# A forgetting-attention kernel on eight cores: value products three turned groups behind, and one exponential moved ahead of a copy

## The chip, the cores and the metric

The kernel runs as one program on the eight cores of one Trainium2 chip. Its time is that of the slowest core, in microseconds of device time (us); several executions are timed and the median is given. Each core works alone on its share: there is no exchange between cores.

## The reference, cut to what matters

One decoder layer, batch 1, 2048 tokens, width 1024, all in float32: a conditioned RMS norm gives h, one projection of h gives queries, keys, values and gates of two attention branches. Branch A is a sliding window of 128 tokens (8 query heads, 2 key heads, sinks). Branch B is the forgetting attention, 8 heads of 64, each causal over all tokens with a bias from the cumulated log of a forget gate:

```
logits = q k^T * scale + cum[q] - cum[k]      (masked where k > q)
p      = softmax(logits);   out = p v
```

Both outputs are multiplied by silu(z), projected, weighted by sigmoid gates and summed, projected once more and added to x; a last RMS norm follows.

## The kernel before

Each core holds two blocks of 128 query tokens (block c and block c + 8). A first stage computes keys and values of all 2048 tokens in 8 pairs of blocks and stores them to device memory. A second stage does everything for the core's own 256 tokens: gate and query projections, 8 window heads (numbers 0 to 7), 8 forgetting heads (8 to 15), output projections, norm. Numbers are split into two parts, called hi (a rounding by a copy on ScalarE) and lo (the difference, by VectorE or GpSimd), whose products are summed.

**The order of the second stage is written by hand.** `second_stage()` (L124) returns one list of steps, and each of the five engines' programs walks this same list and issues what its part of each step is. So the place of a step in the list sets its place in the queue of every engine that takes part. Engines work in order: what waits holds what is behind it. The steps that matter here, for head i:

- `("score", i, c)`, L1276 to L1318, three chunks c of 1024 columns of logits: c = 0 for the first block of queries against half of the keys, c = 1 and 2 for the second block against all. TensorE writes two banks (of four, in turn) with L1314, L1315 and L1317 (the mask, in some); it waits until the exponential of the score two before has read its banks (`s_free`). VectorE takes the maximum: L2010 for c = 0; L2012 for c = 1 and 2, and L2015 joins the two.
- `("exp", i, c)`, ScalarE L1646: the exponential of one chunk to `p`, with its row sum (a read of the accumulator behind it). c = 1 and 2 need the maximum of L2015.
- `("turn_p", i, g)`, six groups g of four 128x128 tiles: TensorE transposes them (L1332) into one of three banks in turn; it first waits (`wait_turn`) until VectorE has read what lay in that bank. ScalarE copies out hi (L1656), VectorE then lo (L2019), which frees the bank. Groups 0 to 3 hold two tiles of chunk 0 and two of chunk 1, so they wait for both exponentials; groups 4 and 5 are of chunk 2. The copies go to a ring of four places, and a copy waits until the value product four groups before has been done.
- `("value", i, g)`, TensorE L1353 (two matmuls, g < 4) or L1357 (four, g = 4 and 5): p^T of the group times v, summed in one bank (VALUE) over the six groups. It needs the lo of its group; g = 0 also waits until the bank has been copied out for the head before (`value_free`).
- `("head_out", i)`, appended by `value()` right behind the product of group 5: ScalarE copies the bank out (L1665, `g_st`), then GpSimd adds and moves rows (L981, L983, L990, `att`).
- `("gate_heads", j)`, in every second iteration: TensorE turns the gates of two finished heads (L1365) into one of the same three banks, VectorE multiplies with `att` (L2052, `az`), which frees the bank, and GpSimd splits (L1006, L1008).
- `("copy_k", h)`, GpSimd L948; `("load_k", h)`, `("load_v", h)`, SP, where `load_v` waits for the last value product of the head two before; `("inverse", i)`, VectorE L2032, L2035 and GpSimd L968; `("split", u)`, the rounding of a weight unit: ScalarE L1427 or L1424, then VectorE and GpSimd L663. In iterations 9 and 10 one unit is rounded and split within the loop.

`turn(i, g)` (L198) appends a `turn_p` and keeps a list `waiting` of groups turned and not yet multiplied; when it holds more than two, the oldest is multiplied. The loop at L204 turns head i and scores head i + 1, for i = 8 to 14:

```
turn 0; exp(i,2); score(i+1,0); turn 1; load_v; exp(i+1,0); score(i+1,1); turn 2; score(i+1,2);
copy_k; gate_heads (i even); turn 3; load_k; inverse; turn 4; exp(i+1,1); turn 5
```

Head 15 comes after the loop (L233 to L254): its six turns have between them `window_products(kt)`, kt = 0 to 3: a sigmoid of the merge gates on ScalarE (`gates`, L1678; the first one behind a table load), twelve matmuls of the first branch's output projection (`y`, L1016 to L1018), and the split of weight unit U_OA + kt + 2, whose rounding on ScalarE waits until the product two units before is done. What is then left in `waiting` is multiplied (L253), and the tail follows: the second branch (`y`, 1), whose last quarter needs `gate_heads` of heads 14 and 15, the merge, the last projection, norm and store.

Of the kernel before, what the change touches and what calls it, by code (L numbers as in the profile page):

```python
# [123 lines left out]
def second_stage():  # L124

    order = []
# [63 lines left out]
    waiting = []  # L190

    def value():
        i, g = waiting.pop(0)
        order.append(("value", i, g))
        if g == 5:
            order.append(("head_out", i))

    def turn(i, g):  # L198
        order.append(("turn_p", i, g))
        waiting.append((i, g))  # L200
        if len(waiting) > 2:
            value()

    for i in range(NH, last):  # L204
        turn(i, 0)
        order.extend([("exp", i, 2), ("score", i + 1, 0)])
        turn(i, 1)
        if i > NH:
            order.append(("load_v", i + 1 - NH))
        order.extend([("exp", i + 1, 0), ("score", i + 1, 1)])  # L210
        turn(i, 2)
        order.append(("score", i + 1, 2))
        if i + 2 <= last:
            order.append(("copy_k", i + 2 - NH))
        if i % 2 == 0:
            order.append(("gate_heads", i // 2 - 1))
        if i == NH + 5:
            order.append(("load_gates",))
        if NH < i <= NH + WD:
            order.append(("round", U_OA + i - NH - 1))  # L220
        turn(i, 3)
        order.extend(([("load_k", i + 3 - NH)] if i + 3 <= last else []) + [("inverse", i)])
        if NH < i <= NH + WD:

            order.append(("split", U_OA + i - NH - 1))
        if i == last - 1:

            order.extend([("fetch", u) for u in LATE_FETCH])
        turn(i, 4)
        order.append(("exp", i + 1, 1))  # L230
        turn(i, 5)

    turn(last, 0)  # L233
# [38 lines left out]

def build(nc, I, out):
    order = second_stage()

    def numbered(*kinds):
# [1902 lines left out]
```

## Time and profile before

| what | us |
|---|---|
| median of 3 runs | 475.66 (475.35 to 516.78) |
| the profiled execution | 476.49 |
| its span, slowest core (core 5) | 474.8 |
| spans of the eight cores | 470.7 to 474.8 |
| TensorE's matmuls busy in the span | 441.4 (93%) |
| median time to landing of a 1 MB load of v | 6.1 |

The time of a run holds a little more than the span, which goes from the first to the last instruction of a core. Times in the rows are us from the start of the span. A line of the timeline is start, length, engine, line, operation, names and shapes; in brackets stands how long its engine idled before it and what released it. Matmuls are pipelined, so their lengths overlap, and the distance between two starts tells more.

### The profile page before, as it was taken

The numbers are of one execution on the slowest core, as the hardware profiler recorded it, in microseconds if no ns is written. First come the engines' busy times: TensorE is split into PE (matmuls) and PEld (weight loads), VectorE is DVE, ScalarE is ACT, GpSimd is POOL, SyncE is SP. The second block draws the span as 40 slices with busy tenths as digits, with TensorE's granted clock in tenths as the row PEclk, the third lists the DMA queues.
The fourth block names the chain that finished last, engine by engine and source line by source line (L and its number), as shares of the span: only waits on it lengthen the run. The fifth ranks groups of instructions, "written<-read, shape, count | busy, mean of one in ns | idle before, by whom it ended". The sixth has DMA issues, their size and how long they took to land.

```text
span 474.8 us, 7866 instructions; the slowest of 8 cores (470.7 to 474.8 us)
## 1 busy us (share of the span) xinstructions
PE 441.4 (93%) x2834; PEld 384.9 (81%) x2834; DVE 324.5 (68%) x606; ACT 254.1 (54%) x467; POOL 166.1 (35%) x189
## 2 busy tenths in 40 slices
PE   3399999999999999999999999999999999999993
PEld 0298899999999999999877788877767677787882
DVE  1897629767676767644498555767679988746956
ACT  3577643433333333331764667767578767784532
POOL 3255522000000000020265845657455755357450
PEclk9999999999999999999999999999999999999998
DMA  7989494477966575433665453877974666828802
GB/s 205 318 305 308 145 278 119 103 203 245 288 165 220 139 220 157 110 90 90 193 206 150 146 162 135 221 224 252 279 273 179 215 230 230 305 76 268 277 1 88
DMA packets 48031, 92.77 MB, mean 195 GB/s; under 512 B 5285, under 2 KB 32357, under 8 KB 44646
## 3 DMA queue, kind: packets, MB, share of 16 engines
q1 hardware_dynamic: 47994, 92.27, 62.9%
q8 instruction: 23, 0.38, 0.3%
q14 instruction: 14, 0.11, 0.1%
HBM read 72.19 MB, written 20.07 MB: 194 GB/s over the span
## 4 chain that ended last, share of the span: by engine, by line
PE 61%; DVE 10%; DMA 10%; ACT 7%; issue 5%; POOL 4%; SPq 1%; DVEq 0%; ACTq 0%; POOLq 0%
PE ps L1016 11%; PE ps L1017 10%; PE ps L1018 10%; PE ps L1054 5%; PE ps L1055 5%; PE ps L1056 5%; DMA ada_a<-in_ada_t 4%; DMA ada_b<-in_ada_t 4%; PE ps L1332 4%; PE ps L1314 3%; PE ps L1353 2%; PE ps L1315 2%; DMA xt<-in_x_t 2%; PE ps L1357 2%; ACT wd_hi L1424 2%
## 5 line engine op out<-in xcount | busy, mean ns | idle before, releaser
L663 POOL TENSOR_TENSOR wd_lo<-raw,wd_hi 128x512 fp32r<-128x512 f32 (+1 forms) x39 | 56.0, 1437 | 198.5 <-ACT wd_hi L1424 181.1
L1016 PE MATMUL ps<-wd_hi,h_own 128*128 128x512 f32 (+1 forms) x144 | 56.4, 392 | 1.5 <-DVE wd_lo L663 1.1
L1018 PE MATMUL ps<-wd_hi,h_own 128*128 128x512 f32 (+1 forms) x144 | 54.9, 381 | 0.0
L1017 PE MATMUL ps<-wd_lo,h_own 128*128 128x512 f32 (+1 forms) x144 | 54.7, 380 | 0.0
L1424 ACT ACTIVATE wd_hi<-raw 128x512 fp32r<-128x512 f32 x64 | 38.8, 629 | 18.2 <-PE ps L1018 16.8
L663 DVE TENSOR_TENSOR wd_lo<-raw,wd_hi 128x512 fp32r<-128x512 f32 (+1 forms) x38 | 29.7, 783 | 22.4 <-ACT wd_hi L1424 15.6
L1476 ACT ACTIVATE k_hi<-ps 128x512 fp32r<-128x512 f32 x16 | 9.3, 596 | 56.7 <-PE ps L1056 56.7
L2019 DVE TENSOR_TENSOR h_own<-ps,h_own 128x512 fp32r<-128x512 f32 x48 | 32.7, 684 | 8.7 <-ACT h_own L1656 8.2
L1332 PEld LDWEIGHTS ps<-ident,p 128*128 128x128 f32 x224 | 26.4, 140 | 13.3 <-DVE h_own L2019 3.5
L1656 ACT ACTIVATE h_own<-ps 128x512 fp32r<-128x512 f32 x48 | 28.8, 600 | 15.4 <-PE ps L1332 15.4
L1332 PE MATMUL ps<-ident,p 128*128 128x128 f32 x224 | 34.2, 275 | 2.7 <-ACT p L1646 2.1
L1016 PE MATMUL ps<-wv_hi,h_odd 128*128 128x264 f32 (+1 forms) x128 | 36.3, 284 | 0.0
L1017 PE MATMUL ps<-wv_lo,h_odd 128*128 128x264 f32 (+1 forms) x128 | 36.2, 283 | 0.0
L1018 PE MATMUL ps<-wv_hi,h_odd 128*128 128x264 f32 (+1 forms) x128 | 36.1, 282 | 0.0
L1782 DVE TENSOR_TENSOR k_lo<-ps,k_hi 128x512 fp32r<-128x512 f32 x16 | 10.9, 689 | 34.6 <-ACT k_hi L1476 34.6
L1016 PEld LDWEIGHTS ps<-wd_hi,h_own 128*128 128x128 f32 x144 | 27.1, 188 | 6.8 <-DVE wd_lo L663 1.1
L1018 PEld LDWEIGHTS ps<-wd_hi,h_own 128*128 128x128 f32 x144 | 27.0, 188 | 5.5
L1017 PEld LDWEIGHTS ps<-wd_lo,h_own 128*128 128x128 f32 x144 | 27.2, 189 | 4.2
L1646 ACT ACTIVATE p<-ps,neg_m 128x1024 f32<-128x1024 f32 x24 | 26.8, 1115 | 3.2 <-DVE neg_m L2010 2.8
L1054 PE MATMUL ps<-h_even,wk_hi 128*128 128x256 f32 x96 | 27.4, 285 | 0.0
L1016 PE MATMUL ps<-wv_hi,h_even 128*128 128x256 f32 (+1 forms) x96 | 27.4, 285 | 0.0
L1054 PE MATMUL ps<-h_odd,wk_hi 128*128 128x256 f32 x96 | 27.3, 285 | 0.0
(311 smaller groups left out, 1365.3 us busy)
## 6 DMA issues: line engine op xcount, KB each, us to landing
raw<-in_w_units SPq DMA_DIRECT2D x52, 512.0 KB, 5.3
xt<-in_x_t SPq DMA_DIRECT2D x8, 1024.0 KB, 9.1
v_parts<-v_st SPq DMA_DIRECT2D x16, 512.0 KB, 5.0
kA<-k_parts SPq DMA_DIRECT2D x8, 1024.0 KB
v<-v_parts SPq DMA_DIRECT2D x8, 1024.0 KB, 6.1
ada_b<-in_ada_t SPq DMA_DIRECT2D x8, 512.0 KB, 16.8
k_parts<-k_hi SPq DMA_DIRECT2D x64, 64.0 KB, 2.5
k_parts<-k_lo SPq DMA_DIRECT2D x64, 64.0 KB, 2.4
```

The source lines that it names most:

```text
L663: engine.tensor_tensor(lo[:, cols], raw_of(u)[:, cols], f32(hi[:, cols]), ALU.subtract).then_inc(done, 1)
L1016: nc.tensor.matmul(o, hi, w_hi, start=begin, stop=False)
L1017: nc.tensor.matmul(o, hi, w_lo, start=False, stop=False)
L1018: return nc.tensor.matmul(o, lo, w_hi, start=False, stop=end)
L1054: nc.tensor.matmul(o, wk_hi[:, k, cols], h[:, k, 0:PT_], start=begin, stop=False)
L1055: nc.tensor.matmul(o, wk_hi[:, k, cols], h[:, k, PT_:2 * PT_], start=False, stop=False)
L1056: return nc.tensor.matmul(o, wk_lo[:, k, cols], h[:, k, 0:PT_], start=False, stop=end)
L1332: last = nc.tensor.transpose(ps[:, turn_bank[key], s * P:(s + 1) * P], p[:, i % 2, a:a + P], ident[:])
L1424: nc.scalar.activation(wd_of(0, u)[:, cols], raw_of(u)[:, cols], ACT.Copy).then_inc(tile_hi, 1)
L1646: nc.scalar.activation(p[:, r, c * D:(c + 1) * D], ps[:, bank:bank + 2, :].rearrange("p b c -> p (b c)"), ACT.Exp, bias=neg_m[:, r, blk:bl ...
L1656: nc.scalar.activation(pt_of(n)[:, :, 0, :], ps[:, turn_bank[key], :].rearrange("p (s t) -> p s t", s=4), ACT.Copy).then_inc(turn_act, 1)
L2019: nc.vector.tensor_tensor(pt_of(n)[:, :, 1, :], ps[:, turn_bank[key], :].rearrange("p (s t) -> p s t", s=4), f32(pt_of(n)[:, :, 0, :]), AL ...
```

## The change

`turn()` keeps one more group back: a value product is issued when four groups are waiting, so the product of a group comes three turns behind its own. This holds for all forgetting heads, and after the last turn three groups are left instead of two. With it `head_out` of head i - 1 moves from behind turn 1 to behind turn 2 of iteration i, and `window_products(0)` in head 15 comes ahead of the last value product of head 14. And `("exp", i + 1, 1)` moves from behind turn 4 to ahead of it; as only ScalarE takes part in that step, it changes ScalarE's queue alone, where the exponential now stands ahead of the copy of group 4. The assignment of banks and ring places is computed from the order of turns and is the same.

```diff
--- before.py
+++ after.py
@@ -198,7 +198,7 @@
     def turn(i, g):
         order.append(("turn_p", i, g))
         waiting.append((i, g))
-        if len(waiting) > 2:
+        if len(waiting) > 3:
             value()
 
     for i in range(NH, last):
@@ -226,8 +226,8 @@
         if i == last - 1:
 
             order.extend([("fetch", u) for u in LATE_FETCH])
+        order.append(("exp", i + 1, 1))
         turn(i, 4)
-        order.append(("exp", i + 1, 1))
         turn(i, 5)
 
     turn(last, 0)
```

## Rows read from the trace of the kernel before

The first group has, after the stretch and its length, the busy time (and number) of TensorE's matmuls, its weight loads, VectorE, ScalarE and GpSimd, then the granted clock, the DMA engines' share and GB/s. The second has total, times and longest.

**Rows 1.** Busy time by stretch, two iterations of the forgetting loop
```profile
375.07:384.50 9.43, 9.05 (x56) 6.84 (x55) 7.66 (x12) 6.62 (x13) 5.09 (x8) 1.00 0.54 188
384.50:394.15 9.65, 9.42 (x59) 6.98 (x57) 8.30 (x14) 7.15 (x14) 5.62 (x9) 1.00 0.62 228
```

**Rows 2.** Waits of TensorE's matmuls, 343 to 415 us
```profile
PE ps L1332 <- ACT p L1646: 2.1, 7, 0.4
```

**Rows 3.** Timeline of TensorE in the first forgetting head (start, length)
```profile
348.91 0.71 PE L1353 MATMUL ps<-h_own,v 128*128 128x512 f32 x2
349.70 0.50 PE L1314 MATMUL ps<-kA,qA_fox 128*128 128x512 f32 x1
```

**Rows 4.** Timeline of TensorE, iteration 11
```profile
379.00 0.50 PE L1314 MATMUL ps<-kA,qA_fox 128*128 128x512 f32 x1
...
381.98 0.60 PE L1332 MATMUL ps<-ident,p 128*128 128x128 f32 x4
382.45 0.73 PE L1353 MATMUL ps<-h_own,v 128*128 128x512 f32 x2
383.56 0.63 PE L1332 MATMUL ps<-ident,p 128*128 128x128 f32 x4 [0.38 <-ACT p L1646]
383.94 0.72 PE L1357 MATMUL ps<-h_own,v 128*128 128x256 f32 x4
384.50 0.39 PE L1314 MATMUL ps<-kA,qA_fox 128*128 128x512 f32 x1
```

**Rows 5.** Timeline of ScalarE and VectorE, iteration 11
```profile
376.32 1.22 DVE L2010 TENSOR_REDUCE neg_m<-ps 128x1 f32<-128x1024 f32 x1 [0.69 <-PE ps L1315]
...
377.26 0.59 ACT L1665 ACTIVATE g_st<-ps 128x512 f32<-128x512 f32 x1
...
377.73 1.12 ACT L1646 ACTIVATE p<-ps,neg_m 128x1024 f32<-128x1024 f32 x1
...
381.64 0.15 DVE L2015 TENSOR_REDUCE neg_m<-part_max 128x1 f32<-128x2 f32 x1
...
381.72 0.60 ACT L1656 ACTIVATE h_own<-ps 128x512 fp32r<-128x512 f32 x1 [0.30 <-PE ps L1332]
...
382.21 1.11 ACT L1646 ACTIVATE p<-ps,neg_m 128x1024 f32<-128x1024 f32 x1
...
382.58 0.67 DVE L2019 TENSOR_TENSOR h_own<-ps,h_own 128x512 fp32r<-128x512 f32 x1
...
383.31 0.60 ACT L1656 ACTIVATE h_own<-ps 128x512 fp32r<-128x512 f32 x1
...
385.77 1.23 DVE L2010 TENSOR_REDUCE neg_m<-ps 128x1 f32<-128x1024 f32 x1 [0.22 <-PE ps L1315]
```

**Rows 6.** Timeline of all engines, iteration 12, with the gate turning
```profile
386.70 0.59 ACT L1665 ACTIVATE g_st<-ps 128x512 f32<-128x512 f32 x1
...
387.44 0.73 POOL L981 TENSOR_TENSOR g_st<-g_st 128x256 f32<-128x256 f32 x1 [4.07 <-ACT g_st L1665]
...
388.71 0.74 POOL L990 TENSOR_TENSOR att<-g_st,moved 64x256 f32<-64x256 f32 x1
...
391.17 0.42 DVE L2052 TENSOR_TENSOR az<-att,ps 128x256 f32<-128x256 f32 x1
...
391.65 0.66 PE L1332 MATMUL ps<-ident,p 128*128 128x128 f32 x4
```

**Rows 7.** Timeline of all engines, last head and tail
```profile
416.15 1.28 ACT L1678 ACT_TABLE_LOAD   x1
...
417.60 0.62 PE L1353 MATMUL ps<-h_own,v 128*128 128x512 f32 x2
...
418.41 1.04 ACT L1427 ACTIVATE wd_hi<-raw 128x1024 fp32r<-128x1024 f32 x1
...
430.32 0.58 ACT L1665 ACTIVATE g_st<-ps 128x512 f32<-128x512 f32 x1
...
431.05 1.35 POOL L981 TENSOR_TENSOR g_st<-g_st 128x256 f32<-128x256 f32 x1 [2.45 <-ACT g_st L1665]
```

## The prediction

> **What bounds the kernel now.** I read the views in this order: busy time by stage, the waits of the matmul engine, its timeline over one head, then ScalarE, VectorE and GpSimd at the same minutes. In what follows T(h,g) is the turning (`turn_p`, four transposes) of group g of head h, V(h,g) its value product, S(h,c) the score of chunk c; copy is ScalarE's L1656, lo is VectorE's L2019. Heads 8 to 15 are the forgetting heads. An iteration of the loop turns head i and scores head i+1.
>
> [rows 1] show that TensorE is the busiest engine, at a granted clock of 1.00: 9.05 us of 9.43 in iteration 11 (no gate turning) and 9.42 of 9.65 in iteration 12 (with one). But a busy record of pipelined matmuls hides holes, so I go by distances between starts. The wait that comes once a head in the seven iterations [rows 2] is for ScalarE's exponentials: 2.1 us, 7 times. [Rows 4] show one iteration: T takes 0.36, V 0.55 to 0.56 (383.94 to 384.50). V(11,3) starts at 382.45 and not at 381.98 + 0.36 = 382.34, held by its lo. T(12,0), the group of four transposes that mixes chunks 0 and 1 of head 12, could follow at 382.45 + 0.55 = 383.00, and starts at 383.56: it waits for exp(12,1), which [rows 5] show starting at 382.21, right behind the fourth-group copy at 381.72 (pitch 0.49), though the maximum that it needs was there at 381.64 + 0.15 = 381.79. So the path through a head is: S(12,2) at 379.00, maximum, 381.79, (copy), exp, T(12,0), S(13,0), maximum, exp(13,0), S(13,2). The matmuls alone would need 0.78 less (part 4).
>
> **The change, part by part.** No instruction is added or taken away; the order of two things moves.
>
> *1. exp(i+1,1) ahead of the copy of group 4.* It can start at 381.79 + 0.05 = 381.84 (0.05 is the usual distance from one engine's end to the next one's start in [rows 5]), so 0.37 earlier. From its start to T(12,0) it is 1.35 (382.21 to 383.56), so T(12,0) moves from 383.56 to 383.19. What gets late: the copy of group 4, from 381.72 to 381.84 + 1.10 = 382.94 (1.10 is 382.21 to 383.31), and its lo from 382.58 to about 383.6, ending 384.27. Queued behind it on ScalarE: copy 5 from 383.31 to 383.44, and copy(12,0), which needs T(12,0) at 383.19 + 0.66 but finds the engine free only at 383.94.
>
> *2. Value products three behind.* V(i,4) no longer follows T(i+1,0) but T(i+1,1), so the late lo of part 1 is not waited for there. What is waited for next is the bank: three banks turn about, so T(12,1) needs lo(11,4) at 384.27, and comes at 383.19 + 0.94 + 1.05 = 385.18 (0.94: 383.56 to 384.50; 1.05 is the score of chunk 0: what is left of the 3.93 from 375.07, where [rows 1] begin, to 379.00 less 0.95 for the score of chunk 1, two pairs of T and V at 0.91 and the 0.11 that S(12,2) waits). The slack is 0.9, so nothing. V's own wait of 0.11 (382.34 to 382.45) goes, but lies beside the wait of T(12,0): by PE alone that one could start at 382.90.
>
> *3. Back to the next S(i+2,2).* S(13,0) moves from 384.50 to 384.13, and its maximum could start 1.27 later, at 385.40. VectorE now has lo 4, lo 5 and lo(12,0) back to back from 383.6, three times 0.62, so it starts at 385.46 where before it was 385.77: 0.31 of the 0.37 is left. On the other hand exp(12,0) at 377.73 was held by the copy-out of the finished head (L1665 at 377.26), 0.13 later than its maximum (376.32 + 1.22, and 0.06) allowed; with V(i-1,5) a turn later that copy-out falls behind the exponential. So S(13,2) comes 0.44 earlier. PE by itself would arrive at 384.13 + 3.82 = 387.95, just at that time (388.00). **A plain iteration gains 0.44.**
>
> *4. Iterations with a gate turning (8, 10, 12, 14).* VectorE's az needs att of head i-1 from GpSimd. V(i-1,5) and so the copy-out move a turn back: it was at 386.70, and is now behind exp(13,0) and copy(12,2), at about 388.3, and GpSimd's three steps (386.70 to 388.71 + 0.74: 2.75 in all) end at 391.1 [rows 6]. Its maximum lets az go at 388.00 + 2.8 = 390.8, so az waits 0.35 and ends at 391.6, as before; T(12,5) needs its bank and starts at 391.65, also as before. Behind that V is immediate and T(13,0) comes at 391.65 + 0.36 + 0.55 = 392.56 (before 393.21). With S(12,2) already 0.44 early, this part gives 0.22, and the stretch to S(14,2) 0.13 more. **A gate iteration gains 0.35.** In iteration 8 att is of a window head and long ready, az is not late, and the same walk gives 0.65.
>
> *5. What the first iteration gives away.* V(8,0) lay at 348.91 inside a wait: S(9,2) at 349.70 was held by exp(9,0) [rows 3]. It leaves that hole without anything taking its place, S(9,2) stays, and the value product is paid at the end: three instead of two follow the last window product. Cost 0.55.
>
> Sum up to T(15,0): 0.65 (8), 0.44 (9), 0.35 (10), 0.44 (11), 0.35 (12), 0.44 (13), 0.22 (14): 2.9 us. Iterations 9 and 10 carry a weight split too; they are bounded by no gain and by 0.78, all that a plain iteration idles (0.56, 0.11, and 0.11 at S(12,2)); I take 0.44 and 0.35, the nearest iterations in kind.
>
> *6. A new wait in head 15.* Now V(14,5) and the copy-out of head 14 stand behind the first window product, and on ScalarE behind the sigmoid of the gates and the rounding of the next weight unit. V(15,0) overwrites that bank: it waits for the copy-out. [Rows 7] give it: table load 416.15, then sigmoid, then rounding at 418.41 (1.04; with the usual overlap the next could start 0.95 later). Without the copy-out in front (0.48 of ScalarE) the row moves up by 0.4 beside the 2.9: rounding at 418.0 in the old clock. It also needs the first window product done, 417.60 plus 0.25. So copy-out at 418.95, done 419.55, V(15,0) at 419.6. PE is at V(15,0) at 417.60 + 0.55 + 0.36 = 418.51. **It idles 1.1 us**, bounds 0.9 (rounding as soon as the product is out) and 1.5 (the ScalarE row doesn't move up). Queued behind it are all window products; their weights are ready (rounding and lo are bound by PE, not the other way about), so nothing eats the wait.
>
> *7. The tail.* After the last value product come copy-out (430.32), GpSimd, az, and the last y products: one chain, so what V(15,5) gains the end gains. Loads: `load_v` and the late weight loads wait for value products that come some 0.9 later in their head; in the median such a load lands in 6.1 us (the table of the time before), and it is used a whole head of 9.4 us later, so SP's queue costs nothing: its next entries, the loads of K, wait for a later score anyway. GpSimd's key copy comes 1.6 later in its head, 1.2 before its score.
>
> Sum: -2.9 + 1.1 + 0.55 = -1.25 us. The profiled execution took 476.49 with a span of 474.8: it would be 475.2 and 473.6. The median of the three runs is 475.66, so 0.83 below the profiled one; I give **474.4 us**.
>
> **Rivals.**
> *A, the end is free.* If the copy-out of head 14 meets an idle ScalarE, the 1.1 isn't paid: 475.66 - 2.35 = 473.3. For it: ScalarE has idle time in that stretch. Against it: the order on ScalarE is written, and the rounding ahead of it needs the window product.
> *B, the head loop gains nothing, slower.* Place: T(i+1,1) in all seven iterations, which needs lo(i,4), now 1.0 later. It has 0.9 of slack; if VectorE takes lo 4 behind something else (inverse, or a maximum that came forward) and it is over 0.9 late plus the 0.4 gained, the wait of T(i+1,0) has merely moved one step. Then parts 5 and 6 stand alone: +1.65, 477.3. It turns slower than before once the loop gains less than 1.65, so under 0.24 an iteration. For it: VectorE is busy 7.66 to 8.30 of 9.4 to 9.65 [rows 1]. Against: in the walk the slack holds in each kind of iteration.
> *C, att is late.* GpSimd's first step takes 0.73 in the loop [rows 6], but 1.35 in the tail [rows 7]. If the shifted copy-out met such a step in iterations 10, 12 and 14, az and T(i,5) would be 0.6 to 1.5 later each; at 1.5 that is 4.5, and the time 475.66 - 1.25 + 4.5 = 478.9.
> The Trainium skill (SBUF — State Buffer, section "Who interferes with whom") speaks to C: a VectorE instruction with two operands in SBUF and a GpSimd one that reads SBUF exclude one another. By that rule the loop is safe, as the lo and the maxima there read the bank, and only the weight splits of iterations 9 and 10 could collide.
> *D, too little to see.* Stalls merely trade places: 475.7.
>
> **Chances.** Forecast 0.55 (own range 473.5 to 475.3), A 0.15, B 0.16 (475.7 to 477.3), C 0.05, D 0.09. The bounds of the terms are: loop 0 to 5.5 (seven times 0.78), wait none to 1.5. The low end, 472.6, is A with 0.1 more in each iteration; the high end, 476.9, leaves out C and the last of B. A measurement of this kernel tells about 2%, 9.5 us, and no case reaches it: faster 0.01, same 0.97, slower 0.02.
>
> **What would show it.** Right: exp(i+1,1) starts within 0.1 of its maximum; T(i+1,0) no longer waits more than 0.3; a plain iteration takes 9.0 and a gate one 9.3; an idle matmul engine for about 1.1 ahead of V(15,0) with ScalarE's L1665 as releaser; three value products before y of the second branch. Wrong: T(i+1,1) waiting for L2019 (B), az waiting for L990 by over 0.5 (C), or no wait ahead of V(15,0) (A).

## The result, and the profile after

The changed kernel takes 473.85 us (median of 9 runs) against 475.56 for the kernel before (9 runs): ratio 0.997, 95% interval 0.9957 to 0.9982. That is 1.4 us less, between 0.9 and 2.0; the forecast was 1.25 us less. Ratios, here and below, are of fast runs alone, while the medians are of all runs, some of which are slow on a few cores at a lower granted clock (514.64 us here, four cores at 0.82 to 0.85), so a difference of medians (1.7 us here) is not the measured gain. The change is clear of noise, and well inside the 2% below which the prediction called no difference. The profiled execution has a span of 472.1 us, on core 1, against 474.8 on core 5.

A span is 470 us long and cores differ by several us before the loop is reached: S(9,2) starts at 349.70 in the profile before and at 348.21 after, though nothing ahead of it was changed, and over the eight cores it lies between 345.6 and 349.7 in the one profile and between 344.6 and 348.2 in the other. So 1.49 of the 2.7 us between the two spans are not the change's. From S(9,2) on, distances inside one core tell more. They repeat within 0.08 us on all eight cores (bold: where the forecast missed):

| stretch | before | predicted | after |
|---|---|---|---|
| iteration 8, S(9,2) to S(10,2) | 9.66 | 9.01 | 8.94 |
| iteration 9 (weight split) | 9.44 | 9.00 | **9.86** |
| iteration 10 (gate, weight split) | 10.20 | 9.85 | 9.91 |
| iteration 11 | 9.44 | 9.00 | 8.95 |
| iteration 12 (gate) | 9.65 | 9.30 | 9.25 |
| iteration 13 | 9.44 | 9.00 | 8.87 |
| S(15,2) to T(15,0) | 4.78 | 4.56 | 4.54 |
| T(15,0) to the second window product | 6.65 | 7.75 | 7.73 |
| from there to y of the second branch | 11.08 | 11.63 | 11.56 |
| from there to its last quarter | 6.75 | 6.75 | **6.31** |
| sum | 87.09 | 85.85 | 85.92 |

The sum is 1.17 us shorter, and behind it the two profiles are alike again (38.01 and 37.97 us to the end). Busy time by stretch, iterations 9, 11 and 12 of the changed kernel (columns as in [rows 1]):

```profile
357.15:367.01 9.86, 9.10 (x57) 6.81 (x55) 9.61 (x14) 7.96 (x15) 6.17 (x8) 1.00 0.55 215
...
376.92:385.87 8.95, 8.83 (x55) 6.99 (x55) 8.41 (x13) 7.20 (x14) 4.45 (x7) 1.00 0.65 236
385.87:395.12 9.25, 8.97 (x58) 7.15 (x57) 8.25 (x14) 7.25 (x14) 5.58 (x9) 1.00 0.66 232
```

Iterations 11 and 12 answer to [rows 1]: the same TensorE work in less time. In iteration 9 VectorE is busy 9.61 us of 9.86: that is the line to explain. TensorE's waits of the whole stretch:

```profile
PE ps L1314 <- ACT p L1646: 1.6, 3, 0.6
PE ps L1353 <- ACT g_st L1665: 0.8, 1, 0.8
PE ps L1332 <- DVE az L2052: 0.8, 3, 0.3
...
PE ps L1016 <- POOL az_lo L1008: 0.4, 1, 0.4
```

The wait of L1332 for ScalarE of [rows 2] is gone from the list. In its place stand three waits of scores for exponentials (S(9,2), from whose hole V(8,0) has gone, and S(11,2) and S(12,2), at the end of the two iterations with a weight split), one of a value product for the copy-out (L1665), and the turnings that wait for az.

Iteration 11, which answers to [rows 4] and [rows 5]:

```profile
376.92 0.50 PE L1314 MATMUL ps<-kA,qA_fox 128*128 128x512 f32 x1 [0.43 <-ACT p L1646]
...
379.56 0.16 DVE L2015 TENSOR_REDUCE neg_m<-part_max 128x1 f32<-128x2 f32 x1
...
379.75 1.12 ACT L1646 ACTIVATE p<-ps,neg_m 128x1024 f32<-128x1024 f32 x1 [0.41 <-DVE neg_m L2015]
...
380.23 0.86 DVE L2032 TENSOR_TENSOR den<-den 128x1 f32<-128x1 f32 x1
...
380.85 1.56 ACT L1656 ACTIVATE h_own<-ps 128x512 fp32r<-128x512 f32 x3
...
381.10 0.63 PE L1332 MATMUL ps<-ident,p 128*128 128x128 f32 x4
...
381.48 1.89 DVE L2019 TENSOR_TENSOR h_own<-ps,h_own 128x512 fp32r<-128x512 f32 x3 [0.19 <-ACT h_own L1656]
...
382.02 0.40 PE L1314 MATMUL ps<-kA,qA_fox 128*128 128x512 f32 x1
```

exp(12,1) starts 0.03 behind its maximum (379.56 + 0.16 = 379.72, and 379.75) with no copy in between; the three copies of groups 4, 5 and (12,0) follow it in one piece from 380.85, and the three lo in one piece from 381.48. T(12,0) is 4.18 behind S(12,2), where it was 4.56: 0.38 gained, 0.37 predicted. S(13,2), which ends the iteration, comes 0.49 earlier in all (8.95 behind S(12,2), where it was 9.44). The line of den (a sum of VectorE in `inverse`) is for later.

The gate turning, iteration 12, which answers to [rows 6]:

```profile
388.15 0.72 POOL L990 TENSOR_TENSOR att<-g_st,moved 64x256 f32<-64x256 f32 x1
...
388.96 0.42 DVE L2052 TENSOR_TENSOR az<-att,ps 128x256 f32<-128x256 f32 x1 [0.38 <-POOL att L990]
...
389.44 0.65 PE L1332 MATMUL ps<-ident,p 128*128 128x128 f32 x4 [0.28 <-DVE az L2052]
```

az idles 0.38 for att (predicted 0.35), and T(12,5) waits for az's bank, as foreseen.

The end of the loop, which answers to [rows 7]:

```profile
414.11 1.04 ACT L1427 ACTIVATE wd_hi<-raw 128x1024 fp32r<-128x1024 f32 x1
...
414.25 0.60 PE L1332 MATMUL ps<-ident,p 128*128 128x128 f32 x4
415.06 0.58 ACT L1665 ACTIVATE g_st<-ps 128x512 f32<-128x512 f32 x1
...
415.69 0.73 PE L1353 MATMUL ps<-h_own,v 128*128 128x512 f32 x2 [0.83 <-ACT g_st L1665]
```

V(15,0) is due at 414.25 + 0.36 = 414.61 and starts at 415.69, released by the copy-out: a new wait of 1.08 us (predicted 1.1).

The tail, also for [rows 7]:

```profile
427.89 1.22 DVE L663 TENSOR_TENSOR wd_lo<-raw,wd_hi 128x1024 fp32r<-128x1024 f32 x1
...
428.02 0.60 ACT L1665 ACTIVATE g_st<-ps 128x512 f32<-128x512 f32 x1 [0.28 <-PE ps L1357]
...
428.76 0.94 POOL L981 TENSOR_TENSOR g_st<-g_st 128x256 f32<-128x256 f32 x1 [2.86 <-ACT g_st L1665]
...
429.60 1.22 DVE L663 TENSOR_TENSOR h_own<-raw,h_own 128x1024 fp32r<-128x1024 f32 x1 [0.49 <-ACT h_own L1427]
...
429.77 1.31 POOL L983 COPY moved<-g_st 64x256 f32<-64x256 f32 x1
...
434.13 0.50 PE L1016 MATMUL ps<-h_own,az_hi 128*128 128x512 f32 x1 [0.41 <-POOL az_lo L1008]
```

L981, 0.73 long in the loop, takes 0.94 here and took 1.35 before. It starts beside a VectorE split (the first L663 above), which still runs for 0.35 us (427.89 + 1.22 against 428.76); before, it was 0.74 (430.58 + 1.21 against 431.05).

**Where the forecast missed: iteration 9.** First three rows of the kernel before, then the same steps after:

```profile
360.43 2.01 POOL L948 CAST kB<-kA 64x1024 fp32r<-64x1024 f32 x2
...
362.66 0.15 DVE L2032 TENSOR_TENSOR den<-den 128x1 f32<-128x1 f32 x1
...
362.93 0.67 DVE L663 TENSOR_TENSOR wd_lo<-raw,wd_hi 128x512 fp32r<-128x512 f32 x1
```

```profile
360.22 2.02 POOL L948 CAST kB<-kA 64x1024 fp32r<-64x1024 f32 x2
360.38 0.90 DVE L2032 TENSOR_TENSOR den<-den 128x1 f32<-128x1 f32 x1
...
361.39 1.40 DVE L663 TENSOR_TENSOR wd_lo<-raw,wd_hi 128x512 fp32r<-128x512 f32 x1
...
362.71 1.87 DVE L2019 TENSOR_TENSOR h_own<-ps,h_own 128x512 fp32r<-128x512 f32 x3
...
363.44 0.66 PE L1332 MATMUL ps<-ident,p 128*128 128x128 f32 x4
...
364.50 1.21 DVE L2010 TENSOR_REDUCE neg_m<-ps 128x1 f32<-128x1024 f32 x1
...
367.01 0.50 PE L1314 MATMUL ps<-kA,qA_fox 128*128 128x512 f32 x1 [0.58 <-ACT p L1646]
```

Before, GpSimd's key copy was done (360.43 to 362.44) when VectorE came to den and the split. After, it starts 3.07 us behind S(10,2), for 1.07 before, as GpSimd's steps behind the moved copy-out come first, while den keeps its place (3.23 for 3.30). So den starts beside the copy: 0.90 long instead of 0.15, ending just when the first half of the key copy does (each half is 1.03 long; 360.22 + 1.03 = 361.25). The split, 0.67 before, takes 1.40 across the second half. lo(9,4) starts at 362.71 with two more lo behind it. T(10,1) loses only 0.2 by that; the maximum of S(11,0), behind all three, starts at 364.50 and could have started at 362.17 + 1.28 = 363.45 (1.28 behind its score, as in iteration 11). S(11,2) starts at 367.01, after a wait of 0.58 for its exponential.

The long den alone does no harm: iterations 11 and 13 have it too (0.86 and 0.88, beside the key copy) and take 8.95 and 8.87. What they lack is the split behind it.

### The profile page after: what moved, and what is told of

Its sections match the earlier page's. It is cut to its first block, busy times and chain, and to the rows that moved or that the text cites. A ratio compares the mean times of both kernels' runs of the same rounds, so it can differ in the third digit from the quotient of the medians.

```text
span 472.1 us, 7866 instructions; the slowest of 8 cores (468.5 to 472.1 us)
## 1 busy us (share of the span) xinstructions
PE 439.4 (93%) x2834; PEld 385.7 (82%) x2834; DVE 324.6 (69%) x606; ACT 253.8 (54%) x467; POOL 167.0 (35%) x189
## 4 chain that ended last, share of the span: by engine, by line
PE 55%; DVE 12%; ACT 10%; DMA 6%; issue 6%; POOL 5%; SPq 4%; DVEq 0%; ACTq 0%; POOLq 0%
PE ps L1016 10%; PE ps L1017 10%; PE ps L1018 10%; PE ps L1054 5%; PE ps L1055 5%; PE ps L1056 5%; DMA squares<-in_ada_t 4%; SPq L750 3%; PE ps L1332 2%; DMA xt<-in_x_t 2%; PE ps L1353 2%; ACT wd_hi L1424 2%; PE ps L1314 1%; DVE h_own L2019 1%; SPq L720 1%
## 5 line engine op out<-in xcount | busy, mean ns | idle before, releaser
L663 POOL TENSOR_TENSOR wd_lo<-raw,wd_hi 128x512 fp32r<-128x512 f32 (+1 forms) x39 | 56.0, 1438 | 202.6 <-ACT wd_hi L1424 181.0
L663 DVE TENSOR_TENSOR wd_lo<-raw,wd_hi 128x512 fp32r<-128x512 f32 (+1 forms) x38 | 30.3, 799 | 24.2 <-ACT wd_hi L1424 16.0
L1332 PEld LDWEIGHTS ps<-ident,p 128*128 128x128 f32 x224 | 26.5, 140 | 12.1 <-issue 3.5
L1332 PE MATMUL ps<-ident,p 128*128 128x128 f32 x224 | 34.1, 275 | 1.8 <-DVE az L2052 0.8
L2019 DVE TENSOR_TENSOR h_own<-ps,h_own 128x512 fp32r<-128x512 f32 x48 | 31.7, 683 | 5.1 <-ACT h_own L1656 4.7
L1656 ACT ACTIVATE h_own<-ps 128x512 fp32r<-128x512 f32 x48 | 27.2, 596 | 8.2 <-PE ps L1332 8.2
```

What stands on the lines that cost most here:

```text
L663: engine.tensor_tensor(lo[:, cols], raw_of(u)[:, cols], f32(hi[:, cols]), ALU.subtract).then_inc(done, 1)
L1332: last = nc.tensor.transpose(ps[:, turn_bank[key], s * P:(s + 1) * P], p[:, i % 2, a:a + P], ident[:])
L1656: nc.scalar.activation(pt_of(n)[:, :, 0, :], ps[:, turn_bank[key], :].rearrange("p (s t) -> p s t", s=4), ACT.Copy).then_inc(turn_act, 1)
L2019: nc.vector.tensor_tensor(pt_of(n)[:, :, 1, :], ps[:, turn_bank[key], :].rearrange("p (s t) -> p s t", s=4), f32(pt_of(n)[:, :, 0, :]), AL ...
```

## The experiments

Distances below are from S(i+1,2) to S(i+2,2), read from the timelines of the slowest core.

**1. The lag alone.**

```diff
-        if len(waiting) > 2:
+        if len(waiting) > 3:
```

> Only the first part of the change: value products three behind, the exponential left where it was. My theory: the two parts need one another. T(i+1,0) stays bound by exp(i+1,1) behind the copy of group 4, so the loop gains only the 0.13 an iteration from the copy-out that falls behind exp(i+1,0), some 0.8 in all, less the 0.4 to 1 that iteration 9 loses to GpSimd's key copy; 0.55 for the moved value product and 1.1 for V(15,0) are paid in full. About 1.0 us slower than before (0.5 to 1.5), ratio 1.001 to 1.003. Rival (the lag brings the gain, the exponential nothing): 1 to 1.5 us faster, ratio 0.997.

Measured: ratio 1.0011 (0.9997 to 1.0025), 475.64 us. Iterations 11, 12 and 13 take 9.32, 9.47 and 9.24 (before 9.44, 9.65, 9.44), 9 takes 9.86, and the first window product to the second 5.30 instead of 4.19: the wait for the copy-out is there in full. The lag by itself gives 0.11 to 0.29 in every iteration but 9, and pays behind the loop for V(15,0) and for the third value product; that it brings the whole gain alone is excluded. Iterations 9 and 10 take 9.86 and 9.91, just what they take in the changed kernel: where a split lies, the moved exponential adds nothing.

**2. The exponential alone.**

```diff
+        order.append(("exp", i + 1, 1))
         turn(i, 4)
-        order.append(("exp", i + 1, 1))
```

> Only the second part: exp(i+1,1) ahead of the copy of group 4, value products two behind as before. My theory: V(i,4) right behind T(i+1,0) now waits for the lo that comes 1.0 late, at about 384.3 in the clock of iteration 11 where it would be due at 383.55; S(i+2,0) comes 0.4 later than before instead of 0.37 earlier. Seven iterations at 0.3 to 0.4 each: 2 to 3 us slower, ratio 1.004 to 1.006. Rival (the exponential brings the gain by itself): about 2.5 us faster, ratio 0.995, since neither 1.1 nor 0.55 is paid.

Measured: ratio 1.0021 (1.0006 to 1.0035), 475.98 us, so 1.0 us slower and not 2 to 3. Iterations 9, 11 and 13 take 9.80, 9.82 and 9.81 (0.36 to 0.38 more), 8 and 12 take 9.80 (0.14 and 0.15 more), 10 is unchanged at 10.19. The timeline shows the wait:

```profile
381.75 0.63 PE L1332 MATMUL ps<-ident,p 128*128 128x128 f32 x4
...
382.88 0.74 PE L1357 MATMUL ps<-h_own,v 128*128 128x256 f32 x4 [0.50 <-DVE h_own L2019]
```

T(12,0) is 4.17 behind its score, as early as in the changed kernel; V(11,4) behind it is due at 382.11 and starts at 382.88, released by lo. The mechanism was as expected, and its size too in the plain iterations; the gate iterations, which the estimate counted in full, lose less. There S(14,0) came late already, 5.71 us behind S(13,2) where a plain iteration has 5.50, and in this run both have 5.87 or 5.88. Neither part gains the time; together they do.

**3. The end repaired.**

```diff
-    window_products(0)
     value()
+    window_products(0)
```

> The changed kernel, with the last value product of head 14 and its copy-out ahead of the first window product again (as they were). My theory: the 1.1 us that V(15,0) waited for the copy-out go and come back nowhere: 1.0 us faster than the changed kernel, 2.4 faster than before, ratio 0.995. The matmuls ahead of V(15,0) show no wait for L1665. Rival (ScalarE bound there, the wait moves to the window product's weights or to the sigmoid): within 0.3 us of the changed kernel, ratio 0.997, with a wait of the same size ahead of y(0,1) or y(0,2).

Measured: ratio 0.9931 (0.9912 to 0.9951), 471.85 us. From S(15,2) to y of the second branch 22.42 us, against 23.83 in the changed kernel: 1.41 less.

```profile
410.73 0.62 ACT L1665 ACTIVATE g_st<-ps 128x512 f32<-128x512 f32 x1
...
413.36 0.71 PE L1353 MATMUL ps<-h_own,v 128*128 128x512 f32 x2
```

The copy-out of head 14 is at 410.73, ahead of the table load, and V(15,0) starts 2.6 us behind it, without a wait. The 1.08 came back whole. Of the other 0.3, 0.2 is V(14,5): it costs 0.27 ahead of the first window product (7.23 us behind S(15,2), for 6.96), where TensorE had a hole, and 0.47 where it stood. The time moved by 1.9 us (0.9931 against 0.997), 0.5 more than these 1.4, which the intervals allow.

**4. The key copy ahead of the finished head's steps.** GpSimd's step moves up by two.

```diff
         order.extend([("exp", i + 1, 0), ("score", i + 1, 1)])
+        if i + 2 <= last:
+            order.append(("copy_k", i + 2 - NH))
         turn(i, 2)
         order.append(("score", i + 1, 2))
-        if i + 2 <= last:
-            order.append(("copy_k", i + 2 - NH))
```

> The changed kernel, with GpSimd's key copy (L948) ahead of the finished head's three steps instead of behind them. My theory of the missed iteration 9: the key copy, 1.6 us later in its head than before, lies beside VectorE's den (0.90 long in iteration 9 of the changed kernel, 0.15 before) and split (1.40 against 0.67), each with two operands in SBUF, and these stand ahead of lo(9,4); T(10,1) and the maximum of S(11,0) come late. With the copy earlier, den is back at 0.15 and the split of iteration 9 at 0.7 to 0.8, iteration 9 takes 9.0 instead of 9.86 (score 2 to score 2), iteration 10 some 0.3 less: 1.0 to 1.3 us faster than the changed kernel, ratio to before 0.9945. Rival (iteration 9 is late because ScalarE has the rounding of a unit, and the long den is harmless): den short, iteration 9 still 9.8, ratio 0.997. Second rival (the key copy's wait for its load holds the finished head's steps): att and az later in gate iterations, no gain.

Measured: ratio 1.0006 (0.999 to 1.0021), 475.28 us: a miss as a repair, and the clearest measurement of the cause. Iteration 9:

```profile
359.54 0.15 DVE L2032 TENSOR_TENSOR den<-den 128x1 f32<-128x1 f32 x1
...
359.81 0.67 DVE L663 TENSOR_TENSOR wd_lo<-raw,wd_hi 128x512 fp32r<-128x512 f32 x1
```

den is 0.15 and the split 0.67 again, at the same place in VectorE's queue and with ScalarE's rounding unmoved, and iteration 9 takes 8.87. So neither the position of the split nor the rounding alone made it 9.86; it took the key copy beside it. But iteration 10 takes 13.29 (and 12 takes 10.05):

```profile
366.73 2.02 POOL L948 CAST kB<-kA 64x1024 fp32r<-64x1024 f32 x2 [4.40 <-issue]
...
370.78 0.42 DVE L2052 TENSOR_TENSOR az<-att,ps 128x256 f32<-128x256 f32 x1 [2.88 <-POOL att L990]
...
371.25 1.11 PE L1332 MATMUL ps<-ident,p 128*128 128x128 f32 x4 [2.79 <-DVE az L2052]
```

GpSimd waits 4.40 us ahead of its key copy, with the finished head's three steps behind it. The profile names no releaser, but the step waits for nothing except its load, issued at 357.6, and a score long done, so it was the load. az idles 2.88, and T(10,5) waits for its bank. The second rival was right beside the theory.

**5. The split behind turn 5.**

```diff
-        if NH < i <= NH + WD:
-            order.append(("split", U_OA + i - NH - 1))
...
         turn(i, 4)
         turn(i, 5)
+        if NH < i <= NH + WD:
+            order.append(("split", U_OA + i - NH - 1))
```

> The changed kernel, with the weight split of iterations 9 and 10 (L663 on VectorE and GpSimd) behind turn 5 instead of behind inverse. Theory: iteration 9 misses its gain because VectorE's split, 1.40 long beside GpSimd's key copy, holds lo(9,4) and with it the bank of T(10,1) and the maximum of S(11,0). With the split behind lo 5, lo 4 starts as soon as its copy is there; iteration 9 takes 9.0 (score 2 to score 2; 9.86 in the changed kernel), iteration 10 9.3 to 9.6 (9.91): 1.0 to 1.4 us faster than the changed kernel in the loop, ratio to before 0.9945. Rival (the split moved behind lo 5 merely meets the maximum of S(i+2,0), which then comes as late): iteration 9 at 9.6 or more, ratio 0.997.

Its 4 runs lie between 473.00 and 499.86 us and give no ratio, so it stands on its profile: iteration 9 takes 9.40, iteration 10 9.93. Half of the loss of iteration 9 comes back, nothing in 10. Both sizes, 9.0 of the theory and 9.6 of the rival, are off; the mechanism is the rival's, as experiment 6 shows.

**6. Both repairs.** The edits of 3 and 5.

> Both repairs on the changed kernel: the split behind turn 5, and the last value product of head 14 ahead of the first window product. If the two losses are separate places on the one path of TensorE, they add: 1.1 + 0.3 for the end and 1.0 to 1.4 for the loop, so about 2.6 us faster than the changed kernel, ratio to before 0.9905 (0.989 to 0.992). Rival (the path passes to something that neither moves, such as the loads of K or V, which come 9 to 10 us after issue): no better than the end repair alone, 0.993.

Measured: ratio 0.993 (0.9917 to 0.9944), 471.46 us; iteration 9 9.38, iteration 10 9.93.

```profile
361.65 0.68 DVE L663 TENSOR_TENSOR wd_lo<-raw,wd_hi 128x512 fp32r<-128x512 f32 x1
...
362.85 1.21 DVE L2010 TENSOR_REDUCE neg_m<-ps 128x1 f32<-128x1024 f32 x1
```

S(11,0)'s maximum could start at 361.00 + 1.27 = 362.27; the split in front of it, and lo(10,0) behind that, push it to 362.85. What was late by lo 4 is now late by the maximum, with 0.6 in place of 1.1. The expected sum of both repairs (0.9905) was missed. The ratio is the one that the rival gives, but its loads of K and V are not what the rows show.

**7. The gate turning behind turn 3**, on the kernel of 6.

```diff
-        if i % 2 == 0:
-            order.append(("gate_heads", i // 2 - 1))
...
         turn(i, 3)
...
+        if i % 2 == 0:
+            order.append(("gate_heads", i // 2 - 1))
```

> As the run with both repairs, and the gate turning of iterations 8, 10, 12 and 14 behind turn 3 instead of ahead of it, so that az has one turn and one value product more before its bank is wanted (by T(i+1,0), not by T(i,5)). Theory: the wait of T(i,5) for az (0.4 in iterations 12 and 14) goes and a gate iteration takes 9.0 like a plain one: 0.25 in each of three iterations, 0.8 to 1.0 us in all, ratio 0.9885. Rival (az, now behind lo 3, comes later than T(i+1,0) wants it, or exp(i+1,1) binds there anyway): no change to the run with both repairs, within 0.3 us.

Measured: ratio 0.9928 (0.9912 to 0.9944), 471.7 us, the same as 6. Iteration 12 takes 9.08 (9.25), but iteration 8 9.13 (8.94), and 10 stays at 9.93. The rival holds: T(i,5) is freed from az and the time goes elsewhere.

**8. The tail's collision.** On the changed kernel:

```diff
-    order.extend([("split", U_OB + 2), ("load_out", 2), ("load_out", 3)])
-    order.extend([("y", 1, 0, 0), ("y", 1, 0, 1), ("gate_heads", last // 2), ("split", U_OB + 3), ("load_out", 4)])
+    order.extend([("load_out", 2), ("load_out", 3)])
+    order.extend([("y", 1, 0, 0), ("y", 1, 0, 1), ("gate_heads", last // 2), ("split", U_OB + 2), ("split", U_OB + 3), ("load_out", 4)])
```

> The changed kernel with the split of weight unit U_OB + 2, both halves of it on VectorE, behind az of the last two heads instead of ahead of the second branch's first products. It measures what two operands in SBUF on VectorE cost GpSimd. Theory: L983 of the last head, 1.31 long in the changed kernel beside that split, is 0.39 as in the loop; att and az of the last head come 0.9 earlier. The unit itself comes later, so y(1,2) waits for its weights and the time gains little: 0 to 0.4 us, ratio 0.996 to 0.997. Rival (L983 is long for another reason, such as the number of partitions it crosses): 1.2 to 1.3 again.

Measured: ratio 0.9975 (0.9959 to 0.9991), 473.47 us.

```profile
431.86 0.39 POOL L983 COPY moved<-g_st 64x256 f32<-64x256 f32 x1
...
433.74 1.23 POOL L1006 TENSOR_SCALAR az_hi<-az 128x256 fp32r<-128x256 f32 x1 [0.68 <-DVE az L2052]
```

L983 takes 0.39 beside no split (1.31 with it): confirmed. The gain is lost further on, as the split now stands beside az_hi (1.23, where 0.70 in the changed kernel) and az_lo, and the time is that of the changed kernel.

**9. The splits out of the loop.** On the kernel of 3:

```diff
-        if NH < i <= NH + WD:
-            order.append(("split", U_OA + i - NH - 1))
...
     turn(last, 0)
-    order.append(("exp", last, 2))
+    order.extend([("exp", last, 2), ("split", U_OA)])
     turn(last, 1)
+    order.append(("split", U_OA + 1))
```

> The changed kernel with the end repair, and the two weight splits taken out of the loop altogether, to behind T(15,0) and T(15,1), where VectorE has no maxima to take. Theory: in iterations 9 and 10 the split stood first ahead of lo 4, then (behind turn 5) ahead of the maximum of S(i+2,0), and both are on the path; without it iteration 9 takes 8.9 and iteration 10 9.25 (9.38 and 9.93 with the split behind turn 5). 1.1 us faster than the run with both repairs, 1.6 faster than the end repair alone; ratio to before 0.990 to 0.991. Rival (what holds iterations 9 and 10 is ScalarE's rounding, 1.07 us, which stays there): unchanged at 9.4 and 9.9, ratio 0.993.

Measured: ratio 0.9915 (0.9887 to 0.9942), 470.56 us. Iterations 9 and 10 take 8.86 and 9.28: the theory to 0.05, and the rounding on ScalarE, which stayed, is cleared. den still takes 0.89 beside the key copy in iteration 9, and costs nothing. So two repairs that have no line in common, the key copy moved (8.87) and the split moved (8.86), each remove the whole loss (experiment 3, on which this run stands, still has 9.85): the cause is the two side by side. 0.45 is given back ahead of the first window product (7.68 behind S(15,2), 7.23 in experiment 3), which now waits for its weights. It has the lowest ratio of the versions, 4.0 us below the kernel before and 2.6 below the changed one; against experiments 3, 6 and 7 the intervals overlap.

**10. The first value product back in its hole.** On the kernel of 9:

```diff
-        if len(waiting) > 3:
+        if len(waiting) > 3 or (i, g) == (NH, 2):
```

> As the run before it, with V(8,0) back behind T(8,2), in the hole in which S(9,2) waits for exp(9,0), and three groups kept back from T(8,4) on. It measures what the first value product costs where it now lies. Theory: TensorE then has 0.55 less to do between S(9,2) and T(9,0), but T(8,5) waits for az and T(9,0) for exp(9,1) at nearly that time, so at most 0.3 us comes back (iteration 8 8.6 to 8.9 for 8.94). Rival (the product is paid in full at its new place, as the prediction booked it): 0.5 us faster.

Measured: ratio 0.9926 (0.9902 to 0.995), 471.43 us; iteration 8 takes 8.94 on the slowest core and 8.92 to 8.94 on the others, the 8.94 of experiment 9.

```profile
350.75 0.42 PEld L1330 LDWEIGHTS ps<-ident,p 128*128 128x128 f32 x4 [0.76 <-DVE az L2050]
350.75 0.66 PE L1330 MATMUL ps<-ident,p 128*128 128x128 f32 x4 [0.32 <-DVE az L2050]
```

V(8,0) fits into the old hole for nothing, and TensorE reaches T(8,5) that much sooner, only to wait there for az's bank, 0.32 us with its matmuls and 0.76 with its first weight load (L1330 and L2050 are lines 1332 and 2052 of the kernel before, as two lines above them are gone). T(8,5) starts 3.22 us behind S(9,2) in both runs. So the product is not paid at its new place in iteration 8: the rival is out, and not even the small gain of the theory (8.6 to 8.9) is seen.

## Why the prediction was nearly right

1. *The path through a head* was read rightly: exp(i+1,1), T(i+1,0), S(i+2,0), maximum, exp, S(i+2,2). Moving the exponential gave 0.38 at T(12,0) for 0.37, and a plain iteration gained 0.49 and 0.57 for 0.44. The term was a little small. exp(13,0) starts at 384.56, with the copy-out behind it, and S(13,2) follows at 385.87 without a wait: from T(12,0) on, TensorE's own work is now what takes the time in the iterations without a split.
2. *The slack of lo(i,4)*, 0.9 by the working, held in the iterations without a split. Experiments 1 and 2 show that the two halves of the change need one another: the lag alone +0.11% (its interval takes in no change), the exponential alone +0.21%, both -0.3%. The prediction had argued this but had not priced the halves.
3. *The gate iterations*: 0.40 in iteration 12 for 0.35, az 0.38 late for 0.35. Iteration 8: 0.72 for 0.65. (In part 4, the score that is "already 0.44 early" is S(13,2), not S(12,2); the sum is right.)
4. *The step that failed* is the sentence that iterations 9 and 10 would gain as their kinds do, in part 4. Iteration 9 lost 0.42 where it should have gained 0.44, and so lies outside the bounds given for it too, whose lower one was no gain. The cause is in part 7, which let the key copy come 1.6 us later and asked only whether its score would wait. It did not; but the copy now lay beside den and the split on VectorE. Rival B came near the place (lo 4 late behind `inverse`), though T(10,1) lost only 0.2 and the maximum of S(11,0) 1.05. Iteration 10 came out near its forecast (0.29 for 0.35). The loop gave 2.29 and not 2.9.
5. *The new wait of V(15,0)*: 1.08 for 1.1, and experiment 3 takes it out whole.
6. *The moved value product*: 0.48 for 0.55.
7. *The tail* gave 0.44 that part 7 booked at nothing: L981 is 0.41 shorter. One more value product stands ahead of the copy-out, which so comes 0.39 later against VectorE's split of unit U_OB + 1, and GpSimd's step meets the end of that split instead of its middle. The prediction had no term for this. The loop's 0.6 too little and this 0.44 nearly cancel, so that the sum is right to 0.1 us is in part luck.

The Trainium skill (SBUF — State Buffer, section "Who interferes with whom") has it that a VectorE instruction with two SBUF operands and a GpSimd instruction that reads SBUF exclude one another. The rows agree three times: den 0.90 against 0.15, the split 1.40 against 0.67, L983 1.31 against 0.39, each with and without its neighbour. The prediction quoted it, saw that the splits of iterations 9 and 10 could collide, and put no price on it; it overlooked den, which also has both operands in SBUF, and the splits of the tail.

What stays open: iteration 10. Without its split it takes 9.28 (experiment 9), what a gate iteration takes (9.25); the split cost it 0.55 before (10.20 against 9.65) and 0.63 after. In the changed kernel that split is 1.33 long, 0.66 more than the 0.67 of an undisturbed one, and the maximum behind it is 0.65 late (374.42, for 372.49 + 1.28). That fits the neighbour as the cause, but no run took the neighbour away there and left the rest in place, so it is not shown.

## What to carry to other kernels

When two engines' steps are reordered, price the pair: an operation moved ahead makes another late, and the gain is only there if the consumer of the late one is moved as well. Ask of every step that slides along not only who waits for it, but what it will lie beside. And look at the two ends of a software pipeline: one more stage of lag cost 1.08 us at the seam with the next stage, where a bank's copy-out had fallen behind unrelated work in the same queue, and two exchanged lines gave it back.

## What the runs showed of the hardware

A VectorE instruction on a single element per partition (den, 0.15 us) took 0.86 to 0.90 us in iterations 9, 11 and 13 of the changed kernel, where a half of GpSimd's key copy (1.03 us, reading SBUF) had started 0.16 to 0.19 us before it; each time it ended within 0.03 us of that half (361.28 and 361.25 in iteration 9). So it was held by what was left of the other instruction, and not in proportion to its own length.

In experiment 4 a load of 1 MB of keys was issued at 357.6, 1.1 us behind one of 1 MB of values. GpSimd was ready for it 4.7 us later and started its copy 9.1 us after the issue.

The same score, S(9,2), starts up to 4.2 us apart on the eight cores of one profile, a difference that arises ahead of the loop, while the loop's own iterations repeat within 0.08 us. So differences of 0.2 us can be read from distances in a profile, where the ratios of the runs are known to 0.6 to 1.3 us either way.
